# Projections of the next head pair placed between the attention steps of the current one, prompt attention layers

## The chip, the cores and the metric

The program runs on all eight cores of one Trainium2 chip. Each core has its own matrix engine (PE), vector engine (DVE), activation engine (ACT), GpSimd (POOL) and a queue for transfers (SP). Every core gets the same program and its own share of the data: one part of a sample grid (1664 latent tokens) and two prompts of 256 tokens. The metric is the device time of the slowest core, in microseconds (us).

## What is computed

Four layers are run over two groups of tokens, the sample (S) and the prompts (P). Layers 0 and 2 are convolution branches, layers 1 and 3 attention branches. The change touches only what layers 1 and 3 do for the prompts, which is plain attention with 16 heads of 64 and a gate:

```python
def na_project(h, w_in):
    q, k, v, z = jnp.split(h @ w_in, 4, axis=-1)
...
def context_attention(q, k, v):
    q = q * (HEAD_DIM ** -0.5)
    def attend(qi):
        s = jnp.einsum('bqhd,bkhd->bhqk', qi, k).astype(jnp.float32)
        p = jax.nn.softmax(s, axis=-1).astype(v.dtype)
        return jnp.einsum('bhqk,bkhd->bqhd', p, v)
...
# prompts, layers 1 and 3
h = modulate(x, norm_g[i], shift, scale)
q, k, v, z = na_project(h, na_w_in[j])
new_k.append(k); new_v.append(v)              # returned as outputs too
out = (context_attention(q, k, v) * jax.nn.silu(z)) @ na_w_out[j]
x = x + gate[:, None] * out
```

## The kernel before

The layers run one after the other, in each layer first S, then P, with a barrier of all engines at the end of each. `na_layer` with the group P handles the 512 prompt tokens of a core as two tiles of 256 (one for each prompt) and walks over 8 head pairs (two heads, 128 channels). The instructions stand on each engine's queue in the order in which the Python code emits them; nothing reorders them, and the small scheduler class only adds a wait on a counter wherever data or a buffer demands it.

For a head pair the code emits first the **projections**: for each of the two tiles a Q, a K and a Z job (`proj_fm`, L340: 8 matmuls of 256 columns), and then one V job (L530: 32 matmuls of 128 columns). A job writes one of four PSUM half tiles in turn, (PS0, PS1) by (lower, upper half). Its result is taken out by another engine: Q by ACT (L502), K by DVE (L507) and then once more by ACT into a staging tile KO for the output of the new keys (L511), Z by ACT with the SiLU function (L516). The V job is taken out in four pieces, each by DVE (L535) and then by ACT into KO (L540); the scheduler lets readers of one PSUM half on different engines run only one after the other, so that these eight steps form a chain. KO has two buffers, each sent to memory by a transfer on SP.

Then comes the **attention** of the pair, in 8 units of 64 queries (both heads side by side). A unit has seven steps, A to G:

- A, L571, PE: scores of 256 keys into PS0 or PS1 (lower half), units alternating;
- B, L596, DVE: the negative row maximum;
- C, L600, ACT: exponential with row sums;
- D, L606 and L608, POOL: reciprocal of the sums (a power of -1), and a diagonal matrix DD with it;
- E, L615, PE: the transposed and scaled probabilities into PS2 (lower half; there is one such place);
- F, L623, ACT: copy of them into SBUF;
- G, L641, PE: product with V into PS3; after the eighth unit DVE multiplies with the gate SZ and writes GT (L648).

The loop at L662 emits, in its iteration k, the steps B(k+1), F(k-1), C(k+1), D(k+1), G(k-2), A(k+2), E(k). ACT's SiLU and its exponential need different function tables: where one follows the other, an ACT_TABLE_LOAD stands between them. After the eight pairs `out_proj` multiplies GT with the output weights. The weights of a pair (1 MB, L94) are called for on POOL's queue two pairs ahead, into three buffers.

Of the kernel before, what the change touches and what calls it, by code (L numbers as in the profile page):

```python
# [145 lines left out]
def build_program(depth=DEPTH, sched=None):  # L146
# [34 lines left out]
    with ExitStack() as st:  # L181
        S = Sched(nc, st)

        def sb(name, shape, dt, stack=st):
            return stack.enter_context(nc.sbuf_tensor(name, list(shape), dt))
# [50 lines left out]
        def wnext(spec):  # L236
# [223 lines left out]
        def na_layer(i, g, lst):  # L460
# [4 lines left out]
            QT = sb("QT%d_%d" % (i, g.gi), [128, T], BF16, lst)
            KT = sb("KT%d_%d" % (i, g.gi), [128, T], BF16, lst)
            SZ = sb("SZ%d_%d" % (i, g.gi), [128, T], BF16, lst)
            V0 = sb("V0%d_%d" % (i, g.gi), [128, NB, 128], BF16, lst)
# [18 lines left out]
            modulate(g, i)  # L487
            kos = {"k": 0}

            for n in range(DBG.get('pairs', NCH)):  # L490
                wb, wk = wnext([(0, 512, "nwp", j * 8 + n, 0)])
                if is_s:
                    if n == 0:
# [6 lines left out]
                for ti in range(len(g.tiles)):  # L500
                    def evq(ps, pk, t0, nt, ti):
                        S.op("act", lambda e: e.activation(out=QT[:, t0:t0 + nt], in_=ps[:, :nt], func=AF.Identity, scale=0.125),  # L502
                             R=[pk], W=[("QT", ti)])
                    proj_fm(wb, wk, 0, g, ti, evq)

                    def evk(ps, pk, t0, nt, ti):
                        S.op("dve", lambda e: e.tensor_copy(out=KT[:, t0:t0 + nt], in_=ps[:, :nt]), R=[pk], W=[("KT", ti)])  # L507
                        if not is_s and 'ko' not in DBG.get('skip', ''):
                            kb = kos["k"] % 2
                            kos["k"] += 1  # L510
                            S.op("act", lambda e: e.activation(out=KO[kb][:, :nt], in_=ps[:, :nt], func=AF.Copy), R=[pk], W=[("KO", kb)])  # L511
                            S.dma("sp", dq["ko%d" % kb], nkT_d[j, n * 128:(n + 1) * 128, t0:t0 + nt], KO[kb][:, :nt], R=[("KO", kb)])
                    proj_fm(wb, wk, 128, g, ti, evk)

                    def evz(ps, pk, t0, nt, ti):
                        S.op("act", lambda e: e.activation(out=SZ[:, t0:t0 + nt], in_=ps[:, :nt], func=AF.Silu), R=[pk], W=[("SZ", ti)])  # L516
                    proj_fm(wb, wk, 384, g, ti, evz)

                for (VV, off, vname) in ((V0, 0, "V0"),):
                    blocks = []  # L520
                    b = 0
                    while off + 128 * b < T:
                        blocks.append((b, off + 128 * b, min(128, T - off - 128 * b)))
                        b += 1
                    for q0 in range(0, len(blocks), 4):
                        quad = blocks[q0:q0 + 4]
                        ps, pk = projps()
                        for qi, (b, t0, m) in enumerate(quad):
                            for c in range(NCH):
                                S.op("pe", lambda e, c=c, qi=qi, t0=t0, m=m: e.matmul(  # L530
                                    ps[:m, qi * 128:(qi + 1) * 128], lhsT=HT[:, c, t0:t0 + m], rhs=wb[:, c, 256:384],
                                    start=(c == 0), stop=(c == NCH - 1)),
                                    R=[wk] + [("HT", c, x) for x in g.tis(t0, m)], W=[pk])
                        for qi, (b, t0, m) in enumerate(quad):
                            S.op("dve", lambda e, qi=qi, b=b, m=m: e.tensor_copy(out=VV[:m, b, :], in_=ps[:m, qi * 128:(qi + 1) * 128]),  # L535
                                 R=[pk], W=[(vname, b)])
                            if not is_s and 'vo' not in DBG.get('skip', ''):
                                kb = kos["k"] % 2
                                kos["k"] += 1
                                S.op("act", lambda e, qi=qi, m=m, kb=kb: e.activation(out=KO[kb][:m, 0:128], in_=ps[:m, qi * 128:(qi + 1) * 128], func=AF.Copy),  # L540
                                     R=[pk], W=[("KO", kb)])
                                S.dma("sp", dq["ko%d" % kb], nv_d[j, t0:t0 + m, n * 128:(n + 1) * 128], KO[kb][:m, 0:128], R=[("KO", kb)])

                if is_s:
                    S.dma("sp", dq["v1"], V1[0:64, 0:NB, :], V0[64:128, 0:NB, :],
                          R=[("V0", b) for b in range(NB)], W=[("V1", b) for b in range(NB)])
                    S.dma("sp", dq["v1"], V1[64:128, 0:NB - 1, :], V0[0:64, 1:NB, :],
                          R=[("V0", b) for b in range(NB)], W=[("V1", b) for b in range(NB)])
# [14 lines left out]
                def emit_A(u, ui):  # L563
                    sp_ = PS[ui % 2]
                    sk = [("PS", ui % 2, 0), ("PS", ui % 2, 1)]
                    q0, k0, nkl = u["q0"], u["k0"], u["nkl"]
                    qti = g.tis(q0, 64)
                    kti = g.tis(k0, nkl)
                    hbs = [(0, 64, None), (64, 128, (64, 64))]
                    for (lo, hi, tp) in hbs:  # L570
                        S.op("pe", lambda e, lo=lo, hi=hi, tp=tp: e.matmul(  # L571
                            sp_[lo:hi, 0:nkl], lhsT=QT[lo:hi, q0:q0 + 64], rhs=KT[lo:hi, k0:k0 + nkl],
                            start=True, stop=(u["tmo"] is None), tile_position=tp),
                            R=[("QT", x) for x in qti] + [("KT", x) for x in kti], W=[sk[0]])
# [12 lines left out]
                def _sm(u, ui):
                    sp_ = PS[ui % 2]
# [40 lines left out]
                def emit_G(u, ui):  # L629
# [172 lines left out]
```

How the kernel before makes its waits and increments, by code:

```python
    def _wait(self, e, semkey, val):  # L43
        kid = semkey if isinstance(semkey, str) else semkey[2]
        if e == "pe" and semkey == "pe":
            return
        if self.waited[e].get(kid, 0) >= val:
            return
        self.waited[e][kid] = val
        sem = self.sem[semkey] if isinstance(semkey, str) else semkey[1]
        self.eng[e].wait_ge(sem, val)
# [25 lines left out]
    def op(self, e, fn, R=(), W=()):  # L77
        self._deps(e, R, W)
        ins = fn(self.eng[e])
        self.cnt[e] += 1
        ins.then_inc(self.sem[e], 1)
        self._commit((e, self.cnt[e]), R, W)
        return ins
# [8 lines left out]
    def dma(self, q, semkey, out, in_, R=(), W=()):  # L92
        self._deps(q, R, W)
        ins = self.eng[q].dma_start(out=out, in_=in_)
        self.dma_cnt[semkey[2]] += 16
        ins.then_inc(semkey[1], 16)
        self._commit((semkey, self.dma_cnt[semkey[2]]), R, W)
        return ins
```

## Time and profile before

| | |
|---|---|
| time, median of two runs | 3625.62 us (3625.47 to 3625.78) |
| the profiled execution's own time | 3632.05 us |
| its span on the slowest core (core 2) | 3630.5 us (other cores 3612.6 to 3620.9) |
| busy share of the span | PE 74%, DVE 42%, ACT 42%, POOL 24% |
| chain that ended last, by engine | PE 63%, ACT 10%, issue 8%, DVE 8%, POOL 5%, DMA 3% |
| mean granted TensorE clock, core 2 | 0.887 |

A "granted clock" of 1.00 is 2.4 GHz and 0.50 is 1.2 GHz; values between are stretches with both. In a row of the timeline the first two numbers are the start from the beginning of the span and the duration, both in us; a row can merge several instructions (xN). The bracket at its end is the idle time of the engine just before, and the instruction that ended it. The end of a matmul in the rows is modelled, so starts are compared with starts where that is possible.

### The profile page before, as it was taken

What the parts mean: (1) busy time and instruction counts of PE and PEld (TensorE: products, weight loads), DVE (VectorE), ACT (ScalarE), POOL (GpSimd) and SP (SyncE); (2) the same over time, 40 slices, a digit from 0 to 9 for tenths busy, and PEclk for the clock granted to TensorE, in tenths of its full rate; (3) what the DMA queues carried; (4) which work ended last, traced back from release to release, by engine and by line L of the source; (5) the groups of instructions that cost most, each with busy time, mean ns of one, the idle gap of its engine ahead of it and who ended that gap; (6) DMA issues with size and microseconds to landing.
All of it is one profiled execution on the core that took longest, in us unless ns stands there. A gap on an engine that the chain in (4) does not pass through costs nothing.

```text
span 3630.5 us, 83982 instructions; the slowest of 8 cores (3612.6 to 3630.5 us)
## 1 busy us (share of the span) xinstructions
PE 2681.7 (74%) x25883; PEld 1559.0 (43%) x26000; DVE 1537.1 (42%) x2309; ACT 1528.7 (42%) x2973; POOL 873.3 (24%) x1293
## 2 busy tenths in 40 slices
PE   1699868857777777775559996894777777777564
PEld 0244425624444444433324442472444444443342
DVE  0300253246666666632240016415666666564225
ACT  0411332345555555534441124224555555552443
POOL 2122004303333332213321200240232223220320
PEclk9799998969999999986679999896999999998666
DMA  9133214841111111123211110243011111112233
GB/s 190 23 53 45 38 18 65 117 70 24 24 24 24 24 24 18 18 46 55 53 24 19 26 17 15 27 61 51 8 23 24 24 24 24 24 18 42 53 63 107
DMA packets 156069, 147.33 MB, mean 41 GB/s; under 512 B 14192, under 2 KB 148464, under 8 KB 155632
## 3 DMA queue, kind: packets, MB, share of 16 engines
q0 software_dynamic: 129680, 108.83, 21.2%
q1 hardware_dynamic: 25952, 33.14, 3.1%
q8 instruction: 218, 3.57, 0.4%
q14 instruction: 219, 1.79, 0.2%
HBM read 226.91 MB, written 17.30 MB: 67 GB/s over the span
## 4 chain that ended last, share of the span: by engine, by line
PE 63%; ACT 10%; issue 8%; DVE 8%; POOL 5%; DMA 3%; SPq 1%; ACTq 0%; POOLq 0%; DVEq 0%
PE PS L400 12%; PE PS L340 11%; PE PS L615 8%; PE PS L381 6%; PE PS L354 6%; PE PS L641 5%; POOL DD L608 4%; PE PS L571 4%; ACT P L600 3%; PE PS L530 3%; PE PS L577 2%; PE PS L314 2%; ACT HT L332 2%; ACT T L451 2%; DVE TR L320 2%
## 5 line engine op out<-in xcount | busy, mean ns | idle before, releaser
L596 DVE TENSOR_REDUCE ST<-PS 128x1 f32<-128x1024 f32 (+1 forms) x544 | 560.8, 1035 | 324.7 <-PE PS L571 114.7
L340 PE MATMUL PS<-HT,WB 128*128 128x512 bf16 (+2 forms) x3030 | 558.7, 347 | 75.2 <-ACT T L444 67.1
L606 POOL TENSOR_TENSOR ST<-ST,NEG 128x1 f32<-128x1 f32 x544 | 298.7, 549 | 1139.7 <-ACT P L600 1136.4
L600 ACT ACTIVATE P<-PS,ST 128x1024 bf16<-128x1024 f32 (+1 forms) x544 | 523.3, 962 | 117.5 <-PE PS L577 37.0
L615 PE MATMUL PS<-DD,P 128*128 128x128 bf16 x3584 | 317.9, 231 | 333.4 <-POOL DD L608 276.8
L400 PE MATMUL PS<-U,DG 128*128 128x512 bf16 (+2 forms) x2944 | 459.1, 316 | 17.2 <-DVE U L387 16.2
L615 PEld LDWEIGHTS PS<-DD,P 128*128 128x128 bf16 x3584 | 221.7, 101 | 547.1 <-issue 545.2
L340 PEld LDWEIGHTS PS<-HT,WB 128*128 128x128 bf16 x3072 | 302.1, 107 | 327.2 <-issue 142.8
L623 ACT ACTIVATE PT<-PS 128x512 bf16<-128x512 f32 (+1 forms) x544 | 297.4, 547 | 250.9 <-PE PS L615 244.6
L400 PEld LDWEIGHTS PS<-U,DG 128*128 128x128 bf16 x2976 | 268.5, 97 | 205.2 <-issue 15.2
L571 PE MATMUL PS<-KT,QT 64*64 64x512 bf16 (+1 forms) x1088 | 220.2, 403 | 148.8 <-ACT P L600 117.4
L626 DVE CAST PT<-PS 128x512 bf16<-128x512 f32 x416 | 285.1, 685 | 67.1 <-PE PS L641 45.4
L608 POOL TENSOR_TENSOR DD<-IDB,ST 128x128 bf16<-128x128 bf16 x544 | 217.3, 400 | 290.4 <-PE PS L582 90.6
L387 DVE TENSOR_TENSOR U<-PS,T 128x512 bf16<-128x512 f32 (+1 forms) x96 | 51.7, 538 | 530.5 <-PE PS L381 495.5
L354 PE MATMUL PS<-GT,WB 128*128 128x512 bf16 (+2 forms) x1516 | 253.1, 329 | 26.9 <-DVE GT L454 19.0
L381 PE MATMUL PS<-HT,WB 128*128 128x512 bf16 (+2 forms) x1520 | 254.4, 328 | 8.6 <-DVE U L387 2.9
L389 POOL TENSOR_TENSOR DG<-IDB,DWW 128x3968 bf16<-128x3968 bf16 x32 | 218.4, 6826 | 147.4 <-PE PS L381 82.5
L314 PE MATMUL PS<-SQ,ONES 128*128 128x512 bf16 (+2 forms) x235 | 88.7, 429 | 214.7 <-ACT SQ L310 211.0
L403 ACT ACTIVATE GT<-PS,PVEC 128x512 bf16<-128x512 f32 (+1 forms) x96 | 54.1, 564 | 421.0 <-PE PS L400 392.1
L354 PEld LDWEIGHTS PS<-GT,WB 128*128 128x128 bf16 x1536 | 144.9, 101 | 134.9 <-issue 39.6
L381 PEld LDWEIGHTS PS<-HT,WB 128*128 128x128 bf16 x1536 | 144.7, 101 | 115.6 <-issue 16.4
L507 DVE CAST KT<-PS 128x512 bf16<-128x512 f32 (+1 forms) x96 | 51.4, 536 | 320.6 <-PE PS L340 320.6
(76 smaller groups left out, 2901.5 us busy)
## 6 DMA issues: line engine op xcount, KB each, us to landing
WB<-nwp POOLq DMA_DIRECT2D x32, 1024.0 KB, 9.2
WB<-ada_w POOLq DMA_DIRECT2D x24, 1024.0 KB, 10.4
WB<-cab POOLq DMA_DIRECT2D x32, 512.0 KB, 6.2
WB<-cz POOLq DMA_DIRECT2D x8, 1024.0 KB, 9.9
WB<-conv_w_out POOLq DMA_DIRECT2D x8, 1024.0 KB, 8.4
WB<-na_w_out POOLq DMA_DIRECT2D x8, 1024.0 KB, 8.8
XS<-xsT SPq DMA_DIRECT2D x1, 6656.0 KB, 25.9
ysT<-T SPq DMA_DIRECT2D x24, 256.0 KB, 2.2
```

Source lines behind the costliest of these rows:

```text
L340: S.op("pe", lambda e, c=c: e.matmul(ps[:, :nt], lhsT=wb[:, c, col0:col0 + 128], rhs=HT[:, c, t0:t0 + nt], start=(c == 0), stop=(c == NCH ...
L354: S.op("pe", lambda e, n=n: e.matmul(ps[:, :nt], lhsT=wb[:, n, jm * 128:(jm + 1) * 128], rhs=GT[:, n, t0:t0 + nt], start=(n == 0), stop=(n ...
L381: S.op("pe", lambda e, c=c, ps=ps, col0=col0: e.matmul(ps[:, :nt], lhsT=wb[:, c, col0:col0 + 128], rhs=HT[:, c, t0:t0 + nt], start=(c == 0 ...
L400: S.op("pe", lambda e, k=k: e.matmul(ps[:, :nt], lhsT=DG[ub][:, k, :], rhs=U[ub][:, uo + k - 15:uo + k - 15 + nt], start=(k == 0), stop=(k ...
L571: S.op("pe", lambda e, lo=lo, hi=hi, tp=tp: e.matmul(sp_[lo:hi, 0:nkl], lhsT=QT[lo:hi, q0:q0 + 64], rhs=KT[lo:hi, k0:k0 + nkl], start=True ...
L596: S.op("dve", lambda e: e.reduce_max(out=stt[:, 0:1], in_=sp_[:, 0:nk], axis=AX.X, negate=True), R=rsk, W=[stk])
L600: S.op("act", lambda e: e.activation(out=P_[:, 0:nk], in_=sp_[:, 0:nk], func=AF.Exp, bias=stt[:, 0:1], scale=1.0, accum_out=stt[:, 2:3]), ...
L606: S.op("pool", lambda e: e.tensor_tensor(out=stt[:, 3:4], in0=stt[:, 2:3], in1=NEG1[:], op=ALU.pow), R=[smk, "NEG1"], W=[("RS", ui % 2)])
L608: S.op("pool", lambda e: e.tensor_tensor(out=DD[ui % 2][:], in0=IDB[:], in1=stt[:, 3:4].to_broadcast([128, 128]), op=ALU.mult), R=["IDB", ...
L615: S.op("pe", lambda e, jj=jj: e.matmul(PS[2][:, jj * 128:(jj + 1) * 128], lhsT=P_[:, jj * 128:(jj + 1) * 128], rhs=DD[ui % 2][:], start=Tr ...
L623: S.op("act", lambda e: e.activation(out=PT_[:, 0:h0], in_=PS[2][:, 0:h0], func=AF.Copy), R=[("PS", 2, 0)], W=[(ptk, 0)])
L626: S.op("dve", lambda e: e.tensor_copy(out=PT_[:, 512:nk], in_=PS[2][:, 512:nk]), R=[("PS", 2, 1)], W=[(ptk, 1)])
```

## The change

The body of a head pair becomes a generator that can be run in pieces: it stops after each of the six Q, K and Z jobs, and after the V job. At the top of each iteration of the attention loop, one such piece of the next pair is emitted (`filler`); seven iterations use up the seven pieces. This holds for the prompts alone: for S the filler does nothing and the order on every engine stays as it was. For the prompts QT, KT, SZ and V0 get two sets of tiles, used by even and odd pairs in turn, and the projections use three PSUM halves in place of four, the upper halves of PS0, PS1 and PS2, which the prompts' attention leaves unused. The first pair has nothing before it, so its projections are emitted in one go, and the last pair's attention has nothing between its steps.

```diff
+        PP_ALL = [(0, 0), (0, 1), (1, 0), (1, 1)]
+        state["pool"] = PP_ALL
...
         def projps():
-            k = state["pp"] % 4
+            pool_ = state["pool"]
+            t, h = pool_[state["pp"] % len(pool_)]
             state["pp"] += 1
-            return PS[k // 2][:, (k % 2) * 512:(k % 2) * 512 + 512], ("PS", k // 2, k % 2)
+            return PS[t][:, h * 512:h * 512 + 512], ("PS", t, h)
...
+            NSET = 1 if is_s else 2
+            QTs = [sb("QT%d_%d_%d" % (i, g.gi, k), [128, T], BF16, lst) for k in range(NSET)]
...
-            for n in range(DBG.get('pairs', NCH)):
+            npairs = DBG.get('pairs', NCH)
+
+            def pair_body(n, filler):
+                sx = n % NSET
+                QT, KT, SZ, V0 = QTs[sx], KTs[sx], SZs[sx], V0s[sx]
                 wb, wk = wnext([(0, 512, "nwp", j * 8 + n, 0)])
...
                     proj_fm(wb, wk, 0, g, ti, evq)
+                    yield "p"
...
                     proj_fm(wb, wk, 128, g, ti, evk)
+                    yield "p"
...
                     proj_fm(wb, wk, 384, g, ti, evz)
+                    yield "p"
...
+                yield "ready"
                 units = []
...
                 for k in range(nu + 2):
+                    filler()
                     if k + 1 < nu:
                         emit_B(units[k + 1], k + 1)
...
+            if NSET > 1:
+                state["pool"] = [(0, 1), (1, 1), (2, 1)]
+            projdone = [False] * npairs
+            gens = []
+
+            def advance(m):
+                if m < npairs and not projdone[m]:
+                    if next(gens[m]) == "ready":
+                        projdone[m] = True
+
+            for n_ in range(npairs):
+                gens.append(pair_body(n_, (lambda m=n_ + 1: advance(m)) if NSET > 1 else (lambda: None)))
+            for n_ in range(npairs):
+                while not projdone[n_]:
+                    advance(n_)
+                for _ in gens[n_]:
+                    pass
+            state["pool"] = PP_ALL
```

Two places show how the order moves; both are in layer 1, prompts. The lines of the changed kernel are 13 further on in the attention steps (L628 is E, L636 is F, L613 is C, L584 is A, L654 is G) and a few in the projections (L344 for L340, L511, L521, L527 for Q, KO and Z, L552 for KO of V, L542 for the V job). A tile's last number, as in QT1_1_1, is its set or buffer.

ACT's queue before, from the last copy F of the first pair to the first exponential C of the second:

```order
L623 ACTIVATE PT1_1_1<-PS2 128x256
L502 ACTIVATE QT1_1<-PS1 128x256
L511 ACTIVATE KO1_1_0<-PS0 128x256
L516 ACTIVATE SZ1_1<-PS0 128x256
L502 ACTIVATE QT1_1<-PS1 128x256
L511 ACTIVATE KO1_1_1<-PS1 128x256
L516 ACTIVATE SZ1_1<-PS0 128x256
L540 ACTIVATE KO1_1_0<-PS0 128x128
...
L600 ACTIVATE P1_1_0,ST1_1_0<-PS0,ST1_1_0 128x256
```

ACT's queue in the changed kernel, iterations 1 to 4 of the first pair's attention:

```order
L521 ACTIVATE KO1_1_0<-PS0 128x256
L636 ACTIVATE PT1_1_0<-PS2 128x256
L613 ACTIVATE P1_1_0,ST1_1_0<-PS0,ST1_1_0 128x256
L527 ACTIVATE SZ1_1_1<-PS1 128x256
L636 ACTIVATE PT1_1_1<-PS2 128x256
L613 ACTIVATE P1_1_1,ST1_1_1<-PS1,ST1_1_1 128x256
L511 ACTIVATE QT1_1_1<-PS2 128x256
L636 ACTIVATE PT1_1_0<-PS2 128x256
L613 ACTIVATE P1_1_0,ST1_1_0<-PS0,ST1_1_0 128x256
L521 ACTIVATE KO1_1_1<-PS0 128x256
L636 ACTIVATE PT1_1_1<-PS2 128x256
```

Each copy F (L636) now stands behind the instruction that takes out the projection emitted in the same iteration, and each SiLU (L527) stands alone between exponentials (L613), where before both SiLUs of a pair had no exponential between them.

PE's queue in the changed kernel, iterations 1 to 3 of the same attention (before, the rows L344 stood together at the head of the pair):

```order
L628 MATMUL PS2<-DD1_1_0,P1_1_0 128x128 x2
L344 MATMUL PS0<-HT,WB2 128x256 x8
L584 MATMUL PS1<-KT1_1_0,QT1_1_0 64x256 x2
L628 MATMUL PS2<-DD1_1_1,P1_1_1 128x128 x2
L344 MATMUL PS1<-HT,WB2 128x256 x8
L654 MATMUL PS3<-PT1_1_0,V01_1_0 64x64 x4
L584 MATMUL PS0<-KT1_1_0,QT1_1_0 64x256 x2
L628 MATMUL PS2<-DD1_1_0,P1_1_0 128x128 x2
L344 MATMUL PS2<-HT,WB2 128x256 x8
L654 MATMUL PS3<-PT1_1_1,V01_1_0 64x64 x4
```

A projection job now stands on PE between one E (L628) and the A, G and E that follow it.

## Rows read from the trace of the kernel before

**Rows 1.** The gate step of each pair, prompts of layer 1, then of layer 3.

```profile
L648 DVE TENSOR_TENSOR GT<-PS,SZ x8: 691/692/692, 1621.2 to 1819.0; 128x512 bf16<-128x512 f32 x8
...
L648 DVE TENSOR_TENSOR GT<-PS,SZ x8: 691/692/692, 3365.2 to 3563.3; 128x512 bf16<-128x512 f32 x8
```

**Rows 2.** Timeline of PE for one pair of layer 1.

```profile
1676.38 0.37 PE L615 MATMUL PS<-DD,P 128*128 128x128 bf16 x2 [0.94 <-POOL DD L608]
...
1677.69 7.93 PE L340 MATMUL PS<-HT,WB 128*128 128x256 bf16 x48
1685.45 1.95 PE L530 MATMUL PS<-WB,HT 128*128 128x128 bf16 x32
...
1694.57 0.37 PE L615 MATMUL PS<-DD,P 128*128 128x128 bf16 x2 [0.96 <-POOL DD L608]
1694.87 0.42 PE L571 MATMUL PS<-KT,QT 64*64 64x256 bf16 x2
...
1704.86 0.37 PE L615 MATMUL PS<-DD,P 128*128 128x128 bf16 x2 [0.81 <-POOL DD L608]
```

**Rows 3.** Timeline of ACT, DVE and POOL for the same pair.

```profile
1677.88 0.69 DVE L648 TENSOR_TENSOR GT<-PS,SZ 128x512 bf16<-128x512 f32 x1 [4.36 <-PE PS L641]
1679.67 0.39 ACT L502 ACTIVATE QT<-PS 128x256 bf16<-128x256 f32 x1 [2.38 <-PE PS L340]
1681.39 0.42 DVE L507 CAST KT<-PS 128x256 bf16<-128x256 f32 x1 [2.82 <-PE PS L340]
1681.96 0.39 ACT L511 ACTIVATE KO<-PS 128x256 f32<-128x256 f32 x1 [1.90 <-PE PS L340]
...
1683.07 1.28 ACT L516 ACT_TABLE_LOAD   x1 [0.72 <-PE PS L340]
...
1684.85 0.42 DVE L507 CAST KT<-PS 128x256 bf16<-128x256 f32 x1 [3.04 <-PE PS L340]
...
1685.71 0.39 ACT L516 ACTIVATE SZ<-PS 128x256 bf16<-128x256 f32 x1
...
1690.89 0.28 ACT L540 ACTIVATE KO<-PS 128x128 f32<-128x128 f32 x1 [0.59 <-DMA nv<-KO]
1691.18 1.28 ACT L600 ACT_TABLE_LOAD   x1
1692.48 0.47 ACT L600 ACTIVATE P<-PS,ST 128x256 bf16<-128x256 f32 x1
...
1695.04 0.39 ACT L623 ACTIVATE PT<-PS 128x256 bf16<-128x256 f32 x1 [1.54 <-PE PS L615]
...
1695.32 0.47 ACT L600 ACTIVATE P<-PS,ST 128x256 bf16<-128x256 f32 x1
...
1702.06 0.42 DVE L596 TENSOR_REDUCE ST<-PS 128x1 f32<-128x256 f32 x1 [1.63 <-PE PS L615]
...
1702.69 0.48 ACT L600 ACTIVATE P<-PS,ST 128x256 bf16<-128x256 f32 x1
...
1704.71 0.96 POOL L94 DMA_DIRECT2D WB<-nwp  x1
```

**Rows 4.** Timeline of ACT, then PE: an E that waited for F.

```profile
1616.11 0.39 ACT L623 ACTIVATE PT<-PS 128x256 bf16<-128x256 f32 x1 [0.99 <-PE PS L615]
...
1616.73 0.37 PE L615 MATMUL PS<-DD,P 128*128 128x128 bf16 x2 [0.18 <-ACT PT L623]
```

**Rows 5.** Stretches: from:to, us, PE busy (instructions), granted clock, DMA share, GB/s.

```profile
1649.00:1653.00 4.00, 4.00 (x24) 0.60 1.09 148
...
1667.00:1670.00 3.00, 1.94 (x16) 0.50 0.00 0
...
934.00:941.00 7.00, 5.23 (x90) 1.00 0.00 1
```

**Rows 6.** Timeline, start of the first pair of layer 1.

```profile
1597.68 0.36 ACT L502 ACTIVATE QT<-PS 128x256 bf16<-128x256 f32 x1
...
1600.15 1.95 PE L530 MATMUL PS<-WB,HT 128*128 128x128 bf16 x32
```

More of the change, by code:

```diff
@@ L464, in na_layer @@
             NB = (T + 127) // 128
[L465 to L468, printed above, removed]
+            NSET = 1 if is_s else 2
+            QTs = [sb("QT%d_%d_%d" % (i, g.gi, k), [128, T], BF16, lst) for k in range(NSET)]
+            KTs = [sb("KT%d_%d_%d" % (i, g.gi, k), [128, T], BF16, lst) for k in range(NSET)]
+            SZs = [sb("SZ%d_%d_%d" % (i, g.gi, k), [128, T], BF16, lst) for k in range(NSET)]
+            V0s = [sb("V0%d_%d_%d" % (i, g.gi, k), [128, NB, 128], BF16, lst) for k in range(NSET)]
             V1 = sb("V1%d_%d" % (i, g.gi), [128, NB, 128], BF16, lst) if is_s else None
@@ L502, in evq @@
                         S.op("act", lambda e: e.activation(out=QT[:, t0:t0 + nt], in_=ps[:, :nt], func=AF.Identity, scale=0.125),
-                             R=[pk], W=[("QT", ti)])
+                             R=[pk], W=[("QT", sx, ti)])
                     proj_fm(wb, wk, 0, g, ti, evq)
+                    yield "p"
                     def evk(ps, pk, t0, nt, ti):
-                        S.op("dve", lambda e: e.tensor_copy(out=KT[:, t0:t0 + nt], in_=ps[:, :nt]), R=[pk], W=[("KT", ti)])
+                        S.op("dve", lambda e: e.tensor_copy(out=KT[:, t0:t0 + nt], in_=ps[:, :nt]), R=[pk], W=[("KT", sx, ti)])
                         if not is_s and 'ko' not in DBG.get('skip', ''):
@@ L513, in na_layer @@
                     proj_fm(wb, wk, 128, g, ti, evk)
+                    yield "p"
                     def evz(ps, pk, t0, nt, ti):
-                        S.op("act", lambda e: e.activation(out=SZ[:, t0:t0 + nt], in_=ps[:, :nt], func=AF.Silu), R=[pk], W=[("SZ", ti)])
+                        S.op("act", lambda e: e.activation(out=SZ[:, t0:t0 + nt], in_=ps[:, :nt], func=AF.Silu), R=[pk], W=[("SZ", sx, ti)])
                     proj_fm(wb, wk, 384, g, ti, evz)
+                    yield "p"
                 for (VV, off, vname) in ((V0, 0, "V0"),):
@@ L545, in na_layer @@
                     S.dma("sp", dq["v1"], V1[0:64, 0:NB, :], V0[64:128, 0:NB, :],
-                          R=[("V0", b) for b in range(NB)], W=[("V1", b) for b in range(NB)])
+                          R=[("V0", 0, b) for b in range(NB)], W=[("V1", 0, b) for b in range(NB)])
                     S.dma("sp", dq["v1"], V1[64:128, 0:NB - 1, :], V0[0:64, 1:NB, :],
-                          R=[("V0", b) for b in range(NB)], W=[("V1", b) for b in range(NB)])
+                          R=[("V0", 0, b) for b in range(NB)], W=[("V1", 0, b) for b in range(NB)])
+                yield "ready"
                 units = []
@@ L573, in emit_A @@
                             start=True, stop=(u["tmo"] is None), tile_position=tp),
-                            R=[("QT", x) for x in qti] + [("KT", x) for x in kti], W=[sk[0]])
+                            R=[("QT", sx, x) for x in qti] + [("KT", sx, x) for x in kti], W=[sk[0]])
                     if u["tmo"] is not None:
@@ L584, in emit_A @@
                                 start=True, stop=True, tile_position=tp),
-                                R=[("QT", x) for x in qti] + [KCk], W=[sk[1]])
+                                R=[("QT", sx, x) for x in qti] + [KCk], W=[sk[1]])
                 def _sm(u, ui):
@@ L638, in emit_G @@
                     for ci, (vv, vn, b, jj) in enumerate(chunks):
-                        rk = [(vn, b)] if vn is not None else [VCk]
+                        rk = [(vn, sx, b)] if vn is not None else [VCk]
                         for (lo, hi) in ((0, 64), (64, 128)):
@@ L649, in emit_G @@
                             out=GT[:, n, qs:qs + nq], in0=ap_[:, 0:nq], in1=SZ[:, qs:qs + nq], op=ALU.mult),
-                            R=[ak] + [("SZ", x) for x in g.tis(qs, nq)], W=[("GT", n, x) for x in g.tis(qs, nq)])
+                            R=[ak] + [("SZ", sx, x) for x in g.tis(qs, nq)], W=[("GT", n, x) for x in g.tis(qs, nq)])
                 if DBG.get('stage', 9) < 2:
-                    continue
+                    return
                 units = units[:DBG.get('units', len(units))]
```

2 lines of the change are left out of this document (1 added, 1 removed).

## The prediction

> **What bounds the kernel now.** The page's chain of waits (table above) says that PE leads overall; but the change touches only the prompts' part of layers 1 and 3, so I went to that stretch. The gate step closes each pair; its first and last start give the length of a pair: (1819.0 - 1621.2)/7 = 28.26 us and (3563.3 - 3365.2)/7 = 28.30 [rows 1], so 28.28. There are 16 pairs, 452 us or an eighth of the span: no change here can move the time by more than a part of that.
>
> Then the timelines of one pair [rows 2, 3]. The reader should see three pieces between two gate steps:
> - the head, from the gate step (1677.88) to the first E (1694.57), 16.69 us: PE runs the six jobs and the V job from 1677.69 to about 1687.4, then PE stands idle while the V results go out in eight alternating steps (last copy 1690.89), the exponential's table is loaded (1691.18), and C, D lead to E;
> - eight units, first E to last E: 1704.86 - 1694.57 = 10.29;
> - the tail from the last E to the gate step: 1677.88 - 1676.38 = 1.50.
>
> Last, the clock by stretches [rows 5]: the head begins at a mean of 0.60, the units run at 0.50 (1.2 GHz), with PE busy 1.94 of 3.00 us; the sample's attention, busier, holds 1.00.
>
> **What is on the path after the change.** Nothing is removed but idle time; the same matmuls and copies are issued in another order. So the question is what each inserted piece waits for, and who waits for it. In iteration k, PE has the inserted job, then G, A, E(k). ACT has the copy of that job's result, then F(k-1), then C(k+1). E(k) needs F(k-1), because there is one place for E's result. So there is one loop: E(k-1) on PE, the job behind it, its copy on ACT, F(k-1) behind that copy, E(k). The job lies not beside the units but inside the loop.
>
> Its parts, start to start:
> - E to the next work of PE: 1694.87 - 1694.57 = 0.30 [rows 2].
> - Job to the start of its copy: 1679.67 - 1677.69 = 1.98 at the lower clock [rows 2, 3]. A job alone is 1.72 there (Q copy to K copy, 1681.39 - 1679.67) and 0.86 at the higher (second K copy to second Z copy, 1685.71 - 1684.85), so 0.26 is latency, and at the higher clock it is 1.12 [rows 3].
> - K: DVE's copy, then ACT's 0.57 later (1681.96 - 1681.39) [rows 3].
> - Z: a table load, 1.28 (1.29 with its release). It stood idle 0.72 us for PE although ACT had been free: the load waits for the job as the SiLU does [rows 3].
> - Copy to F, and F to the next C: 0.28 (1695.32 - 1695.04) [rows 3]. F to E: 1616.73 - 1616.11 = 0.62 [rows 4].
> - C to its E: 1694.57 - 1692.48 = 2.09 [rows 2, 3].
> - V job to the end of its last copy: 1691.18 - 1685.45 = 5.73 at the higher clock [rows 2, 3].
>
> **The intervals from E to E**, at the higher clock:
> 1. K: 0.30 + 1.12 + 0.57 + 0.28 + 0.62 = 2.89.
> 2. Z: 0.30 + 1.12 + 1.29 + 0.28 + 0.62 = 3.61.
> 3. Q, but the exponential's table must come back: F 0.39, load to C 1.30, C to E 2.09, less the 0.62 at which the E before stood: 3.16. (By the loop with Q: 0.30 + 1.12 + 0.28 + 0.62 = 2.32; the longer one holds.)
> 4. K: 2.89.
> 5. Z: 3.61.
> 6. V: 0.30 + 5.73 + 0.62 = 6.65; the second return of the exponential's table is hidden in it.
> 7. Nothing inserted, C behind F: 0.28 + 2.09 - 0.62 = 1.75.
>
> Sum 24.56, against 10.29 now. The tail stays 1.50. The head shrinks from 16.69 to the gate step's 0.69, B to C 0.63 (1702.69 - 1702.06), and 2.09, so 3.41 [rows 3]; the Q job inserted there (1.98) is hidden by it. A pair with insertions: 24.56 + 1.50 + 3.41 = 29.47, against 28.28.
>
> **The clock.** Each job at the lower clock adds 0.86. After the V interval, tail and head PE has been mostly idle for some 10 us, so each pair starts at the lower clock, as now. In the trace the jobs Q, K and Z still run low at a pair's head (the Z job ended when the load began, 1683.07, 5.4 us after the first) and the next ones high [rows 2, 3]. I take the K and Z of intervals 1 and 2 low, the rest high: + 1.72, so 31.19. Bounds: all high, 29.47; all low, with V's 1.95 doubled [rows 2] and interval 3 at 3.18 by the loop, 34.88.
>
> **The sum for a layer.** First pair: its projections still come in one go, so only the part behind its first E grows, 24.56 + 1.72 + 1.50 - 11.79 = + 15.99. Six pairs: 6 x (31.19 - 28.28) = + 17.46. Last pair, with nothing inserted: 3.41 + 10.29 + 1.50 - 28.28 = - 13.08. With three PSUM halves the fourth job of the first pair must wait for the Q copy (1597.68 + 0.36), and three more jobs of 0.86 put the V job at 1600.6, not 1600.15: + 0.5 [rows 6] (0 to 1.7). Together + 20.9, for two layers + 42.
>
> **Costed at nothing.** The call for weights (0.96 on POOL [rows 3]) moves from the end of a pair to between D(0) and D(1): D(1) has the 2.89 or more of interval 1; without that cover it would be 0.96 x 14 = 13. The three PSUM halves: a half's last result went out an iteration or more earlier. Steps A, B and D: they end while F still waits. The KO transfers: the same number on SP, in the same order. The second tile sets remove waits only.
>
> **A rule on table loads.** In the row the load ends at 1692.46 and the exponential starts at 1692.48; the copy before ends at 1691.17 and the load starts at 1691.18 [rows 3]: a switch costs its 1.28 and no more. The Trainium skill (ScalarE: Activation LUTs, What ACT_TABLE_LOAD costs) gives a switch 2.66 us, of which 1.38 is a drain beside the load, and tells the author to batch by table set, which this change undoes. By that figure the two further exposed loads of 14 pairs would add about 39 us more, an estimate of 3706; the row shows no such drain, and I go by the row.
>
> **Rivals.**
> - *The clock stays low all through a pair.* For it: 0.50 in the units now [rows 5], and idle gaps of 1 to 2.5 us remain in each interval. Against: PE would be busier than it is. The same sum with 34.88: 19.68 + 39.60 - 13.08 + 0.5 = 46.7 a layer, + 93: 3719. Chance 0.18.
> - *The clock is high throughout.* For it: the sample's attention holds 1.00 with PE busy 5.23 of 7.00 us [rows 5]. Against: the low start of every pair. 8.8 a layer, + 18: 3643. Chance 0.12.
> - *SiLU's load runs ahead under the job.* Then intervals 2 and 5 lose 1.29 each, 36 over 14 pairs: 3631. Against it the 0.72 wait [rows 3]. Chance 0.06.
> - *Faster: the jobs really lie beside the units.* It would need E(k) not to be behind the inserted copy; that is decided by whether ACT gets F(k-1) done before the copy of job k, which by the order above it cannot unless the queue is passed by. Then the PE time of the head, 1687.4 - 1677.69 = 9.7, leaves 14 pairs: - 136, 3490. The Trainium skill (Perfetto Trace Analysis, Optimization Strategy) says that interleaving stretches with different contended engines may help; here the contended thing is a loop across engines and not one of them. Chance 0.04.
> - Forecast as summed: 0.60.
>
> **The numbers.** The profiled execution took 3632.05, which the sum would bring to 3674; the median of the runs shown is 6.4 lower, 3625.62, and the forecast for it is 3667. The range, 3615 to 3725, takes in the high-clock, low-clock and load-ahead cases with a few us of unknowns; left out are the faster case and the far sides of the others. About 2% is what a measurement here can tell from no change: below 3553 lies only the faster case, 0.04; above 3698 most of the low-clock case and a little of the forecast's own upper side, 0.16; the rest, 0.80, is within.
>
> **What would show it.** In the changed profile: gate steps 31 us apart and the last pair's about 15; E to E near 2.9 to 3.8 (K), 3.6 to 4.5 (Z), 6.7 (V); four table loads in a pair in place of two, F idle until PE's job and not until E; the V chain as long as now. Wrong if F starts before the job's copy, if E-to-E stays near 1.5, if the loads start before their job ends, or if the clock in the units differs from a low start and a high rest.

## The result, and the profile after

The changed kernel is slower: 1.024 times the time of before, with an interval from 1.0228 to 1.0252. Times 3625.62 us that is 3713, so + 87 us; the forecast was + 42 and 3667. The profiled execution took 3710.27 us, its span is 3708.7 us (core 1; the others 3699.0 to 3708.6), against 3632.05 and 3630.5 before: 78.2 us longer both ways (the profiled execution of before stood 6.4 above its median). The direction came out as forecast, the size did not: it lies at the rival "the clock stays low all through a pair" (3719). The profiles of e4 and, on one die, of e5 below fell into a disturbed, slower execution, so that no row of e4 is shown and those of e5 are from its other die.

The gate steps, rows of the view by tile in layer 1 and in layer 3 (in the second row the first two of the ten belong to the sample):

```profile
L661 DVE TENSOR_TENSOR GT<-PS,SZ x8: 691/692/692, 1640.6 to 1857.0; 128x512 bf16<-128x512 f32 x8
...
L661 DVE TENSOR_TENSOR GT<-PS,SZ x10: 292/691/692, 3305.3 to 3640.8; 128x512 bf16<-128x512 f32 x9, 128x128 bf16<-128x128 f32 x1
```

In layer 1 the first gate step comes 19.4 us later than in [rows 1] and the last 38.0 later (1857.0 - 1819.0). In layer 3 the last stands 77.5 later (3640.8 - 3563.3). So nearly all of the span's 78.2 arises in these two stretches. The single gate steps of layer 1 start at 1640.58, 1674.10, 1707.89, 1741.39, 1774.91, 1808.44, 1841.96 and 1857.04: six pairs of 33.56 on average in place of 28.28, and a last one of 15.08.

The timeline of one pair (core 1; as in [rows 2, 3], where the jobs stood together):

```profile
1677.33 0.37 PE L628 MATMUL PS<-DD,P 128*128 128x128 bf16 x2 [0.62 <-POOL DD L621]
1677.50 1.92 PE L344 MATMUL PS<-HT,WB 128*128 128x256 bf16 x8
1679.52 0.42 DVE L517 CAST KT<-PS 128x256 bf16<-128x256 f32 x1 [4.07 <-PE PS L344]
1680.09 0.38 ACT L521 ACTIVATE KO<-PS 128x256 f32<-128x256 f32 x1 [2.80 <-DVE KT L517]
1680.37 0.38 ACT L636 ACTIVATE PT<-PS 128x256 bf16<-128x256 f32 x1
...
1680.89 0.37 PE L628 MATMUL PS<-DD,P 128*128 128x128 bf16 x2 [1.13 <-ACT PT L636]
1681.06 1.91 PE L344 MATMUL PS<-HT,WB 128*128 128x256 bf16 x8
1683.06 1.28 ACT L527 ACT_TABLE_LOAD   x1 [1.85 <-PE PS L344]
...
1685.15 0.37 PE L628 MATMUL PS<-DD,P 128*128 128x128 bf16 x2 [1.58 <-ACT PT L636]
...
1688.49 0.37 PE L628 MATMUL PS<-DD,P 128*128 128x128 bf16 x2 [0.66 <-ACT P L613]
...
1696.31 0.37 PE L628 MATMUL PS<-DD,P 128*128 128x128 bf16 x2 [1.58 <-ACT PT L636]
...
1704.20 0.37 PE L628 MATMUL PS<-DD,P 128*128 128x128 bf16 x2 [3.87 <-ACT PT L636]
...
1706.12 0.37 PE L628 MATMUL PS<-DD,P 128*128 128x128 bf16 x2 [1.29 <-POOL DD L621]
```

The loop can be read row by row: E (L628) at 1677.33, the inserted job right behind it, DVE's copy of its result 2.02 us after the job's start, ACT's copy to KO 0.57 later, only then F (L636), then the next E. F needs only E's result, yet it starts 3.04 us after E's start, where that was 0.47 in [rows 2, 3]. The jobs last 1.9 us, as at 1.2 GHz; the stretches say why (from:to, us, PE busy and its instructions, granted clock, DMA share, GB/s):

```profile
1674.00:1707.60 33.60, 21.27 (x144) 0.50 0.29 48
1685.10:1688.50 3.40, 2.69 (x17) 0.50 0.84 155
```

The clock is at the lower level for the whole pair, also in a piece where PE is busy 2.69 of 3.40 us. Over the six pairs from 1640 to 1842 the mean is 0.53: behind three of the V jobs the clock rose for some 4 us, while PE stood nearly idle waiting for the V copies, and it was at 0.50 again for the next job.

The groups from 1640 to 1842, six pairs:

```profile
L628 PE MATMUL PS<-DD,P 128*128 128x128 bf16 x96 | 17.9, 290 | 70.1 <-ACT PT L636 54.6 <-POOL DD L621 11.5 <-ACT P L613 4.0
L527 ACT ACT_TABLE_LOAD x12 | 15.4, 1283 | 22.1 <-PE PS L344 22.1
```

E is now kept waiting by F (54.6 of 70.1 us), where in the view of before (1621 to 1820) it waited for POOL's matrix (35.1 of 37.6). There are two table loads to SiLU in a pair (12 in six), and as many back; those to SiLU each wait 1.8 us for the job (22.1 / 12).

### The profile page after: what moved, and what is told of

The parts are those of the page before. It is cut to its first block, busy times and chain, and to the rows that moved or that the text cites. A ratio compares the mean times of both kernels' runs of the same rounds, so it can differ in the third digit from the quotient of the medians.

```text
span 3708.7 us, 83983 instructions; the slowest of 8 cores (3699.0 to 3708.7 us)
## 1 busy us (share of the span) xinstructions
PE 2755.6 (74%) x26000; PEld 1590.4 (43%) x26000; DVE 1529.7 (41%) x2309; ACT 1558.7 (42%) x3001; POOL 873.1 (24%) x1293
## 3 DMA queue, kind: packets, MB, share of 16 engines
q0 software_dynamic: 129680, 108.83, 20.9%
## 4 chain that ended last, share of the span: by engine, by line
PE 62%; ACT 12%; DVE 9%; issue 8%; POOL 5%; DMA 3%; SPq 1%; ACTq 0%; POOLq 0%; DVEq 0%
PE PS L404 12%; PE PS L344 11%; PE PS L628 8%; PE PS L385 6%; PE PS L358 6%; PE PS L654 5%; PE PS L584 4%; PE PS L542 4%; ACT P L613 4%; POOL DD L621 3%; PE PS L590 2%; PE PS L318 2%; ACT HT L336 2%; ACT T L455 2%; DVE TR L324 2%
## 5 line engine op out<-in xcount | busy, mean ns | idle before, releaser
L344 PE MATMUL PS<-HT,WB 128*128 128x512 bf16 (+2 forms) x3072 | 616.8, 367 | 75.0 <-ACT T L448 70.3
L628 PE MATMUL PS<-DD,P 128*128 128x128 bf16 x3584 | 317.4, 231 | 428.9 <-POOL DD L621 240.6
L613 ACT ACTIVATE P<-PS,ST 128x1024 bf16<-128x1024 f32 (+1 forms) x544 | 523.2, 962 | 142.4 <-PE PS L590 36.7
L628 PEld LDWEIGHTS PS<-DD,P 128*128 128x128 bf16 x3584 | 221.0, 100 | 642.9 <-issue 641.0
L344 PEld LDWEIGHTS PS<-HT,WB 128*128 128x128 bf16 x3072 | 317.7, 113 | 344.0 <-issue 149.6
L636 ACT ACTIVATE PT<-PS 128x512 bf16<-128x512 f32 (+1 forms) x544 | 296.2, 545 | 185.1 <-PE PS L628 177.8
L584 PE MATMUL PS<-KT,QT 64*64 64x512 bf16 (+1 forms) x1088 | 223.0, 411 | 69.2 <-ACT P L613 68.3
L385 PE MATMUL PS<-HT,WB 128*128 128x512 bf16 (+2 forms) x1536 | 254.8, 327 | 5.7 <-DVE U L391 3.1
L385 PEld LDWEIGHTS PS<-HT,WB 128*128 128x128 bf16 x1536 | 143.2, 100 | 112.9 <-issue 15.0
```

The source lines that it names most:

```text
L344: S.op("pe", lambda e, c=c: e.matmul(ps[:, :nt], lhsT=wb[:, c, col0:col0 + 128], rhs=HT[:, c, t0:t0 + nt], start=(c == 0), stop=(c == NCH ...
L385: S.op("pe", lambda e, c=c, ps=ps, col0=col0: e.matmul(ps[:, :nt], lhsT=wb[:, c, col0:col0 + 128], rhs=HT[:, c, t0:t0 + nt], start=(c == 0 ...
L584: S.op("pe", lambda e, lo=lo, hi=hi, tp=tp: e.matmul(sp_[lo:hi, 0:nkl], lhsT=QT[lo:hi, q0:q0 + 64], rhs=KT[lo:hi, k0:k0 + nkl], start=True ...
L613: S.op("act", lambda e: e.activation(out=P_[:, 0:nk], in_=sp_[:, 0:nk], func=AF.Exp, bias=stt[:, 0:1], scale=1.0, accum_out=stt[:, 2:3]), ...
L628: S.op("pe", lambda e, jj=jj: e.matmul(PS[2][:, jj * 128:(jj + 1) * 128], lhsT=P_[:, jj * 128:(jj + 1) * 128], rhs=DD[ui % 2][:], start=Tr ...
L636: S.op("act", lambda e: e.activation(out=PT_[:, 0:h0], in_=PS[2][:, 0:h0], func=AF.Copy), R=[("PS", 2, 0)], W=[(ptk, 0)])
```

## The experiments

The ratios are to the kernel before, measured on the same chip.

**e1_dummy: is it the clock?** Matmuls whose result nobody reads are added to the changed kernel ahead of each E, to keep PE at work. They can only add time, unless the clock rises.

```diff
+                        if not is_s and n + 1 < npairs:
+                            for _ in range(16 if k == 6 else 6):
+                                S.op("pe", lambda e: e.matmul(PS[3][:, 512:768], lhsT=HT[:, 0, 0:128], rhs=HT[:, 0, 0:256],
+                                                              start=True, stop=True), R=[("HT", 0, 0)], W=[("PS", 3, 1)])
                     if k < nu:
                         emit_E(units[k], k)
```

> Changed kernel plus matmuls whose result nobody reads (6 of 256 columns ahead of each E, 16 ahead of E(6), first seven pairs of each prompt attention layer, into a PSUM half that stands free). They go where PE waited for F. Theory (the loss over the forecast is the clock, low because PE is never dense): the granted clock rises well above the 0.50 of the changed kernel, a job takes 0.86 in place of 1.72 and the V job 1.95 in place of 3.6; five jobs and one V job a pair in the loop, 14 pairs: 14 x (5 x 0.86 + 1.7) = 84 us less than the changed kernel, ratio to before 1.000 to 1.006. Rival (the clock is low for another reason, or the cost is in the copies and loads): clock stays at 0.50, the added matmuls lie in waits or lengthen them by some 0.2 us an interval, ratio 1.024 to 1.03.

Measured: 1.0069, from 1.0039 to 1.0099, just above the expected 1.000 to 1.006: with more work it is 1.7% faster than the change. Stretches of one pair (core 3):

```profile
1669.20:1672.90 3.70, 3.70 (x20) 0.50 0.02 4
1676.40:1679.70 3.30, 2.31 (x22) 1.00 1.07 154
1669.20:1698.70 29.50, 22.18 (x204) 0.90 0.31 55
```

And its timeline, a job at the higher clock and the load behind it:

```profile
1676.53 1.03 PE L344 MATMUL PS<-HT,WB 128*128 128x256 bf16 x8
...
1677.64 1.28 ACT L527 ACT_TABLE_LOAD   x1 [0.92 <-PE PS L344]
```

The clock rises after the first filled stretch, the job shrinks from 1.9 to 1.03 and the wait of the load from 1.85 to 0.92. The six pairs between the first and the last but one gate step take 28.92 on average, 4.64 less than in the change; its profiled execution is 59.2 us shorter (3651.07). So the low clock holds about 60 of what the change lost, net of the added work; the loop as such, with the added matmuls in it, costs about what the case "high throughout" had (29.47 a pair). The rival by which the clock would not matter fell.

**e2_no_silu: what the table switches cost.** Z is taken out by a plain copy; the gate's SiLU is left out, and with it the two loads to SiLU and the two back in each pair.

```diff
-  ...activation(out=SZ[:, t0:t0 + nt], in_=ps[:, :nt], func=AF.Silu)
+  ...activation(out=SZ[:, t0:t0 + nt], in_=ps[:, :nt], func=AF.Silu if is_s else AF.Copy)
```

> Changed kernel with a plain copy in place of SiLU for the prompts' gate in layers 1 and 3 (the gate's SiLU is left out), so that no function table is switched within the pairs. Theory: intervals 2 and 5 lose the 1.29 of the load each, interval 3 falls back to the loop, by 0.1 or so, V's interval stays: 2.7 x 14 = 38 us less, ratio to before 1.013. By the page's 2.66 for a switch it would be 75 us less, 1.003. If the loads are hidden: no change, 1.024.

("The page's 2.66" is the figure of the Trainium skill, ScalarE: Activation LUTs, What ACT_TABLE_LOAD costs, that the prediction cites.) Measured: 1.0044, from 1.003 to 1.0057, 71 us below the change. The sum alone would speak for the longer switch. The timeline (core 7) doesn't:

```profile
1678.60 0.37 PE L628 MATMUL PS<-DD,P 128*128 128x128 bf16 x2 [1.13 <-ACT PT L636]
1678.76 1.91 PE L344 MATMUL PS<-HT,WB 128*128 128x256 bf16 x8
...
1681.57 0.37 PE L628 MATMUL PS<-DD,P 128*128 128x128 bf16 x2 [0.30 <-ACT PT L636]
...
1684.55 0.37 PE L628 MATMUL PS<-DD,P 128*128 128x128 bf16 x2 [0.30 <-ACT PT L636]
```

With the job still at 1.91, the E to E of both Z goes from 4.26 to 2.97 and 2.98, and that of Q behind the return of the exponential's table from 3.34 to 2.98: 1.29 + 1.28 + 0.36 = 2.93 a pair, 41 in 14 pairs. A switch is the load's 1.28 and nothing beside it. The other 30 us are the clock again. A pair whose jobs all run low takes 30.6, as 33.56 less 2.93 would have it, but the pairs between the first and the last but one gate step average 29.07 in layer 1 and 27.68 in layer 3, since in this kernel the clock takes two levels for the same code; stretches of two pairs:

```profile
1671.80:1702.40 30.60, 21.39 (x148) 0.56 0.29 52
1762.10:1788.80 26.70, 16.86 (x146) 0.69 0.34 60
```

**e3_copy_later: is it the copy ahead of F?** Same jobs, same places on PE; the copies of Q, K and Z are emitted one iteration later, behind C.

```diff
-            evac(ps, pk, t0, nt, ti)
+            if late is not None and late["on"]:
+                late["new"].append(lambda: evac(ps, pk, t0, nt, ti))
+            else:
+                evac(ps, pk, t0, nt, ti)
...
                     filler()
+                    late["old"], late["new"] = late["new"], []
...
+                    for f in late["old"]:      # behind C(k+1)
+                        f()
```

> Changed kernel in which the copies of Q, K and Z jobs are emitted one iteration later, behind C, so that F no longer stands behind the copy of the job just inserted; the V job and its copies as in the changed kernel. Theory (the job lay in the loop E, job, copy, F, E): the E to E intervals with a job fall from 3.3 to 4.3 us to PE's own 0.30 + 1.71 + 0.55 = 2.6 at the low clock, 1.7 at the high; the second SiLU moves behind the last C, so the exponential's load stands in the head, + 1.28. Low: 4.9 x 14 = 69 us less, ratio 1.005. High: 150 less, ratio 0.983. Rival (the units are bound by something else, such as POOL's steps): the intervals stay above 3 and the ratio above 1.015.

Measured: 0.9985, from 0.9937 to 1.0034, between the two figures. The timeline (core 6; E is L632, F L640, the Q copy L515):

```profile
1667.97 0.37 PE L632 MATMUL PS<-DD,P 128*128 128x128 bf16 x2 [0.94 <-POOL DD L625]
1668.14 1.91 PE L344 MATMUL PS<-HT,WB 128*128 128x256 bf16 x8
1668.49 0.38 ACT L640 ACTIVATE PT<-PS 128x256 bf16<-128x256 f32 x1 [1.56 <-PE PS L632]
...
1669.23 0.38 ACT L515 ACTIVATE QT<-PS 128x256 bf16<-128x256 f32 x1
...
1670.48 0.37 PE L632 MATMUL PS<-DD,P 128*128 128x128 bf16 x2
...
1672.74 0.29 PE L632 MATMUL PS<-DD,P 128*128 128x128 bf16 x2
1672.87 1.04 PE L344 MATMUL PS<-HT,WB 128*128 128x256 bf16 x8
...
1674.24 0.29 PE L632 MATMUL PS<-DD,P 128*128 128x128 bf16 x2
```

F starts 0.5 us after E, while the job runs, and E to E falls to 2.51, 2.26 and 1.50 where it was 3.56, 4.26 and 3.34; the first of these is still at the lower clock (the job takes 1.91), the third at the higher (1.04). So the loop through the copy is shown. The clock is mixed (0.62 to 0.76 by pair), the V interval is as long as in the change (7.9), and from the last E of a pair to the first of the next it takes 6.0 in place of 4.73, since the exponential's load now stands there.

**e6_block: the same jobs of the changed kernel, but six in iteration 0 and V in iteration 6.**

```diff
-                    filler()
+                    for _ in range({0: 6, 6: 1}.get(k, 0)):
+                        filler()
```

> Changed kernel in which all six Q, K and Z jobs of the next pair are emitted in iteration 0 of the current pair's attention, one behind the other, and the V job in iteration 6 as in the changed kernel. Theory (single jobs among the units hold the clock at its low level; a dense block raises it; both SiLUs together need one switch and back): the clock rises to 1.00 within the block, as at a pair's head before; gate step to first E 8 to 9 us, intervals 1 to 5 near 1.5 to 2, V interval 6.7 to 8; a pair 26 to 28 in place of 33.5; ratio 0.995 to 1.005. Rival (the attention between the blocks keeps the clock low whatever the jobs' order): clock 0.50 in the block too, six jobs at 1.72, a pair above 30, ratio above 1.012.

Measured: 1.0026, from 1.0013 to 1.0038, as expected. The head's jobs on PE, and two stretches behind (core 5):

```profile
1663.84 6.96 PE L344 MATMUL PS<-HT,WB 128*128 128x256 bf16 x40
...
1670.96 1.03 PE L344 MATMUL PS<-HT,WB 128*128 128x256 bf16 x8 [0.16 <-ACT SZ L527]
```

```profile
1668.00:1672.00 4.00, 3.84 (x32) 0.89 0.91 122
1676.00:1680.00 4.00, 2.89 (x24) 0.50 0.01 4
```

With the jobs back to back from 1663.84 the clock is up in the stretch from 1668 (the last job takes 1.03) and at 0.50 again in the units; with the same jobs one by one, each waiting behind a copy, no job of the change ran above 0.50 in the pair shown. So the jobs as such don't hold PE at 1.2 GHz; their scattering between these waits goes with it (with shorter waits, in e2, the clock rose in some pairs). Against the change this version is 78 us faster, but it also takes the copies out of five intervals and needs one switch to SiLU a pair, so that the 78 are not the clock's alone. Against before nothing is gained: the first E comes 8.7 us after the gate step (1663.44), behind all six jobs.

**e4_beside, e5_beside2, e7_beside3: a version in which the jobs do lie beside the units.** All copies stand an iteration or more later and behind C; the order is V, K, K, Q, Q, Z, Z; V's four pieces are spread over iterations; both SiLUs stand together behind the last C, and an exponential of one column brings its table back before the next pair; a fourth PSUM half is used. The core of e4:

```diff
+                    at = late["at"]
+                    p = vquad(blocks)
+                    for it, f in zip((1, 2, 3, 3), p):
+                        at.setdefault(it, []).append(f)
                     yield "p"
+                    for it, col, ti, ev in ((2, 128, 0, evk), (3, 128, 1, evk), (4, 0, 0, evq), (5, 0, 1, evq), (7, 384, 0, evz), (7, 384, 1, evz)):
+                        proj_fm(wb, wk, col, g, ti, lambda *a, it=it, ev=ev: at.setdefault(it, []).append(lambda: ev(*a)))
+                        yield "p"
...
+                    for f in late["at"].pop(k, []):      # behind C(k+1)
+                        f()
+                    if k == 8 and not is_s and n + 1 < npairs:
+                        S.op("act", lambda e: e.activation(out=EXS[:], in_=EPSB[:, 0:1], func=AF.Exp), R=["EPSB"], W=["EXS"])
```

> A version built on the loop theory: order of the inserted jobs V, K, K, Q, Q, Z, Z; all copies an iteration or more later and behind C; the four V pieces spread over three iterations; both SiLUs together after the last C, then one exponential of a single column that brings the table back early; four PSUM halves. Theory: E to E 2.6 at the low clock, 1.7 at the high; head 3.2, last interval and tail about 4. Pair 23 us (low) or 18 (high) in place of 28.28 before; with the last pair of a layer at 15: before less 100 us (ratio 0.972) to less 173 us (0.952). Rival (the V copies or the loads cost the same wherever they stand): a pair stays above 27 and the ratio above 0.99.

Measured: 0.9863, from 0.9801 to 0.9925: a gain, but a third to a half of what was expected. In its profile the KO copies waited for KO transfers, which the next tests. e5: four KO buffers in place of two (`% 2` to `% 4`), one V piece in each iteration, and the job that reuses V's PSUM half an iteration later (the cut shows the V pieces):

```diff
-                    for it, f in zip((1, 2, 3, 3), p):
+                    for it, f in zip((1, 2, 3, 4), p):
```

> e4 with the two stalls taken out that its timeline showed: four KO buffers in place of two (a copy waited up to 3.4 us for a KO transfer that shared the transfer engines with the 1 MB of weights), and one V piece an iteration, with the job that reuses V's PSUM half one iteration later. Theory (what is left is PE's own queue and the head): E to E 1.7 to 2.6 in all intervals, none of 6; tail and head 6; a pair 20 to 22 us in place of 28.28; before less 85 to 110 us, ratio 0.970 to 0.977. Rival (the V pieces cost their chain of 0.9 each wherever they stand): a pair stays at 24, ratio 0.986 as e4.

Measured: 0.9827, from 0.9803 to 0.9851; missed again. The timeline of core 0 shows the place:

```profile
1677.78 0.96 POOL L94 DMA_DIRECT2D WB<-nwp  x1
...
1679.33 2.69 SPq L94 DMA_DIRECT2D nv<-KO  x2
...
1685.98 0.38 ACT L520 ACTIVATE KO<-PS 128x256 f32<-128x256 f32 x1 [2.62 <-DMA nv<-KO]
```

The KO copy waits 2.62 us for a buffer whose transfer was issued at 1679.33, 6.65 us earlier, just after the call for the next 1 MB of weights; F and E wait behind it (the E at 1686.78 stood 2.86 for F). e7: six KO buffers (`% 4` to `% 6`), and the call for weights goes from iteration 0 to iteration 7:

```diff
-                wb, wk = wnext([(0, 512, "nwp", j * 8 + n, 0)])
+                wb, wk = wnext([(0, 512, "nwp", j * 8 + n, 0)], 2 if is_s or n == 0 else 1)
...
+                    if k == 7 and not is_s and n + 1 < npairs and sched is not None and wst["issued"] <= min(wst["idx"] + 1, len(sched) - 1):
+                        w_issue(wst["issued"], sched[wst["issued"]])
+                        wst["issued"] += 1
```

> e5 with six KO buffers in place of four, and the call for the 1 MB of weights moved from iteration 0 to iteration 7 of a pair, since a KO copy still waited 2.6 us for a KO transfer that ran beside the weights. Theory (nothing but PE's queue and the unit's own steps is left in the intervals): E to E 1.5 to 1.8 wherever the clock is high, a pair 18 to 20 us in place of about 23 in e5; before less 120 to 145 us, ratio 0.960 to 0.968. Rival (the transfers only move and meet the SiLU copies or the head): a pair stays at 22 to 23, ratio 0.982 as e5.

Measured: **0.9589**, from 0.9571 to 0.9606, slightly better than expected and faster than both kernels by far: about 149 us below before. The gate steps of layer 1, a stretch of one pair, and its timeline (core 0; E is L638, F L646):

```profile
L671 DVE TENSOR_TENSOR GT<-PS,SZ x8: 692/692/692, 1621.0 to 1739.8; 128x512 bf16<-128x512 f32 x8
```

```profile
1659.50:1668.00 8.50, 7.43 (x78) 1.00 0.46 106
```

```profile
1662.64 0.27 PE L638 MATMUL PS<-DD,P 128*128 128x128 bf16 x2 [0.26 <-ACT KO L541]
1662.75 1.04 PE L345 MATMUL PS<-HT,WB 128*128 128x256 bf16 x8
1663.06 0.38 ACT L646 ACTIVATE PT<-PS 128x256 bf16<-128x256 f32 x1 [0.27 <-PE PS L345]
...
1664.12 0.28 PE L638 MATMUL PS<-DD,P 128*128 128x128 bf16 x2
```

The seven pairs, the last of them without jobs, take (1739.8 - 1621.0)/7 = 16.97. The third E of the pair is at 1662.64, its F at 1663.06 and the next E at 1664.12, with a whole job between: the seven intervals of this pair, from 1659.49 to 1670.41, make 10.92, near the 10.29 of [rows 2], and PE, busy 7.43 of 8.50 us, holds the higher clock. Which of e7's two edits freed the KO copies was not separated, nor what each of e4's edits gives.

**e8_spin_before: would the clock alone have helped the kernel before?** The unread matmuls in the old kernel: 24 behind the second A, 4 ahead of each E.

```diff
                 emit_A(units[1], 1)
+                    spin(24)
...
                     if k < nu:
+                        spin(4)
                         emit_E(units[k], k)
```

> The kernel before, plus matmuls whose result nobody reads in the prompts' attention: 24 of 256 columns behind the second A, where PE waits some 5 us for the V copies, and 4 ahead of each E. Theory (PE's clock follows how densely it is worked, and costs time only where PE's work is on the path): the clock rises towards 1.00 in the units and at the next pair's head, whose first three jobs then take 0.86 in place of 1.72; 2.6 us a pair less, the units about as long as now; 16 pairs: 40 us less, ratio 0.989. Rival (the units themselves gain or lose as much): units shorter by 0.1 to 0.2 each, ratio 0.982, or the added matmuls delay each E by 0.2 to 0.4, ratio 1.00 or above.

Measured: 1.0011, from 0.9983 to 1.0039; missed. The clock did rise (core 4; the units, then the jobs at the head):

```profile
1661.00:1671.90 10.90, 8.14 (x85) 1.00 0.00 1
1671.90:1679.00 7.10, 7.10 (x84) 1.00 1.05 160
```

But the pairs are as long as before, (1810.7 - 1614.3)/7 = 28.06. The timeline shows what took the place of the gain:

```profile
1654.44 0.63 PE L571 MATMUL PS<-KT,QT 64*64 64x256 bf16 x4 [5.46 <-ACT KO L540]
1655.01 5.12 PE L658 MATMUL PS<-HT 128*128 128x256 bf16 x24
...
1671.91 5.41 PE L340 MATMUL PS<-HT,WB 128*128 128x256 bf16 x48
...
1683.61 0.28 ACT L540 ACTIVATE KO<-PS 128x128 f32<-128x128 f32 x1 [1.66 <-DMA nv<-KO]
```

The jobs take 5.41 in place of 7.93 [rows 2], but the third copy of the V chain now waits 1.66 for a KO transfer (0.86 before; from 1640 to 1700 a transfer of new keys takes 4.7 us in the median and not 3.0), and where A waits for the V copies, the 24 matmuls stand behind it and delay E. The eight units, with four added matmuls ahead of each E, took 10.04 at 1.00 (first E 1660.74, last 1670.78) against 10.29 at 0.50 [rows 2]. So this run doesn't price the clock in the old kernel: the matmuls that it adds are on the path.

## Why the prediction was wrong

The step that failed is **the clock**: "I take the K and Z of intervals 1 and 2 low, the rest high: + 1.72". Measured: 0.50 over the 33.60 us of a pair, and every job low. In layer 1 the miss is 17.1 us: six pairs of 33.56 in place of 31.19 (14.2), and a first gate step 19.4 later in place of 16.5 (2.9). By the prediction's own sums the clock alone, low in place of mixed, is 25.8 a layer (46.7 - 20.9); 8.7 of that was hidden by intervals that were summed too long, so that the clock was missed by more than the total shows. My ground was the head of before, in which the jobs run low for 5.4 us and then high. There they stand back to back; e6 shows that the same jobs in a block still bring the clock up, and e1 that filling the gaps does so too and gives back about 60 us. What holds the clock low in the change beyond this is not shown. I had the evidence for the rival (0.50 in the units, with gaps that remain in each interval) and set against it a busier PE; 2.69 busy of 3.40 us still ran at 0.50, while the sample's 5.23 of 7.00 [rows 5] held 1.00. So the busy share of a stretch didn't settle the level here.

Point by point, with the sums of the low case:

- **The loop through the copy**: right. E to E measured 3.56 (K; 3.75 summed), 4.26 (Z; 4.47), 3.34 (Q; 3.18), 7.89 (V; 8.6), 1.92 (1.75); head 3.23 (3.41), the tail before it 1.50 (1.50). Together 33.52, from last E to last E, against 34.88; the over-estimate is mostly E to job, 0.17 in place of the 0.30 that I took from E to the next A, and V's chain. Six times the 1.36 is nearly all of what a layer (38.0) stays below the 46.7 summed. e3 takes the copy out of the loop and shows F at once behind E.
- **Table loads**: right. Four a pair, each behind its job, a switch 1.28; e2 takes 2.93 a pair away with two switches to SiLU and two back. The longer switch by the Trainium skill (ScalarE: Activation LUTs, What ACT_TABLE_LOAD costs) isn't seen in any row here. That its estimate of 3706 lies close to 3713 is chance: the clock made up what the loads did not cost.
- **First and last pair**: right by mechanism; the first gate step came 19.4 later (20.2 in the low case), and the last pair took 15.08, summed 15.20.
- **"Costed at nothing", the call for weights**: right for the changed kernel, where D(1) had its cover: POOL had it done at 1679.49, and the E that needs it came at 1680.89. For the versions that went on the call was not free: in e5 the small KO transfers beside it take 5.5 us in the median and not 1.6, and hold ACT.
- **The faster rival**: its condition, F(k-1) done before the copy of job k, is what e7 meets by another order on ACT's queue; it was priced at 3490, and 0.9589 x 3625.62 is 3477. That the two are so close is in part luck, since e7 changes more than this order.

Still open: what decides between the two levels of the clock for the same code in e2, and which edit of e4, e5 and e7 weighs how much.

## What to carry to other kernels

Work that is put between the steps of a loop across engines brings its result's copy with it; emit that copy behind the step that the loop waits for, an iteration later, and only then does the work lie beside the loop. With the copies of Q, K and Z moved alone, + 2.4% became no change from before (e3, 0.9985); the - 4.1% of e7 took the V pieces, the table loads, the staging buffers and the call for weights as well. When jobs that stood back to back are scattered, price them at the lower clock as the likely case, unless a row shows PE at the higher level in the same pattern of gaps. Then look at what comes next: here small output transfers beside a large load of weights, and table switches that are better gathered.

## What the runs showed of the hardware

- Added matmuls whose results nobody reads made a kernel 1.7% faster (e1), because the granted clock of a pair went from 0.50 to 0.90; in the old kernel a rise to 1.00 (e8) gained nothing, with the added matmuls on the path.
- The same instructions ran at two levels in one execution: in e2 a pair at 0.56 took 30.6 us, a later one at 0.69 took 26.7.
- The time from issue to landing of a 64 KB KO transfer depends on what runs beside it. In e5 those issued from 1681 to 1684, with the weights called for at 1677.78 still under way (11.2 us to landing), took 5.7 in the median, and one issued from 1687 to 1689 took 2.1. In the view of the transfers, from 1640 to 1700, e5's (columns: queue, count, KB each, median us to landing):

```profile
nv<-KO SPq DMA_DIRECT2D x9, 64.0 KB, 5.5
```

and e7's, with the call moved and more buffers:

```profile
nv<-KO SPq DMA_DIRECT2D x15, 64.0 KB, 1.9
```
